# A hybrid attention and gMLP layer on eight cores: the order of its 168 weight items rebuilt

## The chip, the cores and the metric

One Trainium2 chip, all 8 of its cores. The time is device microseconds of the slowest core, the median of the runs. The time before is 734.42 us (3 runs, 731.73 to 735.86).

## What is computed

One layer of a decoder trunk for a prompt (512 tokens) and for 8 samples of 8 tokens, D_MODEL 2048. Cut to what matters:

```python
q, k, v, z_b, u, v_a, z_a, g_a, g_b = split(x @ w_in + b_in)       # 3 groups x 8 heads x 128 for q, k, v
for g, (window, dilation) in enumerate(((128, 1), (512, 4), (2048, 16))):
    o[g], lse[g] = dilated_attention(rope(q[g]), rope(k[g]), v[g]) # sample tokens also read cached k, v
o_b = merge(o, softmax(lse))
y_b = o_b * silu(z_b)
v_n = layer_norm(gelu(v_a))
y_a = gelu(u) * (tril(w_s) @ v_n + b_s) * silu(z_a)                # chunks of 128
merged = sigmoid(g_a) * (y_a @ w_o_a) + sigmoid(g_b) * (y_b @ w_o_b)
y = layer_norm(alpha * x + merged @ w_out)                         # also out: new k, v and v_n of the samples
```

## The kernel before, in words

Each core has 72 rows of its own (64 of the prompt, 8 of a sample) and computes k, v and v_a for the further tokens that its rows read: 424 token columns in all. All cores stream the same weights. They come as 168 **items** of 1 MB, each in two halves of 512 KB, in the order of the list `ITEMS`. The order is written by hand: eight **frames** of 18 items, one for each head (`frame_items`), each with the nine q, k and v blocks of the head and nine or so others out of `REST_OF_FRAME`; then 24 items for branch B (`ob`) and the output (`out`).

An item passes four engines, each of which goes through the list in its own loop over n. SP issues its two halves into a ring of three items. ScalarE rounds a half to the upper part `wh` (L685). VectorE subtracts to get the lower part `wl` (L385, "the split"). TensorE multiplies with both. ScalarE and VectorE work three items ahead of TensorE (`LEAD`), so at item n they wait for, round and split item n + 3, and the ring holds up to three more behind that; SP waits for the split of item n - 3 before it issues item n.

How long TensorE works on an item depends on its columns. Wide items are k and v of group 0 (392 columns) and `va` (264); k and v of the other groups have 136 to the part, q, `zb`, `u`, `za` have 72. `gate`, `oa`, `ob` and `out` items have the 72 rows as the stationary side and 512 columns: twelve matmuls an item. Weights are 1 MB for each of them.

After an item, ScalarE copies its sum out of PSUM (`put`, with Gelu for `va`), VectorE adds the upper part (`add_upper`), and turns q and k by their position (`turn_by_position`: two `rot`, one `stc`, one sum), between the two splits of its loop's step. TensorE takes a buffer again when it has been read.

A head's attention is a chain of steps, each at an item of the frame: **scores** on TensorE at item 8 of the frame (they wait for all six q and k turned and for the head's cached k and v), the mask and maximum on VectorE at 8, exp on ScalarE at 9, the scaling at 10, the turn of V (transposes, `("v", ...)` in `TURNS`) at 11, that of the weights P at 13, the product with V (**pv**, L630) at 15. The head's cached k and v (448 KB each) are issued by SP ahead of item 9 of the frame, into one buffer, after the pv of the head before. Its new k and v are stored six items after the turn of V.

The gMLP values `va` are transposed one item after they are computed. VectorE takes the statistics of the first half at `AT_STATS[0]`, and at item 53, the last of frame 2, those of the second half, followed there by the first row tile's normalisation, after a square root on ScalarE; the other two tiles follow four items later. The **mix** (`tril(w_s) @ v_n`, 48 small matmuls, L590) is one step of frame 4, at item 79. GpSimd loads and masks `wst` for it (L466), after item 17, and loads the bias rows of the gates once v_n is done.

In the end, `ob` items alternate with `out` items: BRANCH_B[0:4], OUT[0], BRANCH_B[4:6], OUT[1], BRANCH_B[6:8], OUT[2], OUT[3]. When both items of an `ob` sum are done, VectorE merges (L974) and TensorE transposes the merged rows (step "m"), at the item after the sum's last. The rows of x, ln_g and ln_b (576 KB each) are loaded by SP ahead of item 137, into columns of the x tile that no wide item reads any more, in pieces of 512 bytes. `residual` uses x from item 164 on, the last VectorE part (L1055, L1060) ln_g and ln_b.

Items named below, old list: frame 0 is items 0 to 17, frame 1 18 to 35, frame 5 90 to 107, frame 7 126 to 143; `ob` and `out` are 144 to 167.

Of the kernel before, what the change touches and what calls it, by code (L numbers as in the profile page):

```python
# [102 lines left out]
ITEMS += BRANCH_B[0:4] + OUT[0] + BRANCH_B[4:6] + OUT[1] + BRANCH_B[6:8] + OUT[2] + OUT[3]  # L103
# [82 lines left out]
def head_at(n, pos):  # L186

    f, off = divmod(n - pos, FRAME)
    return f if off == 0 and 0 <= f < HEADS else None
# [3 lines left out]
SHAPES = [(POS_PV - 1, "zb", 0, 0, 4), (FRAME + POS_PV - 1, "zb", 0, 4, 8), (item_no("u", 0, 7) + 2, "u", 0, 0, 8),  # L193
# [42 lines left out]
def build(nc, x_t, x_rows, w_items, bias_t, bias_gates, cache_k, cache_v, w_st, bs_rows, ln_v_g, ln_v_b, ln_g, ln_b,  # L236
# [3 lines left out]
    with ExitStack() as ctx:  # L240
# [36 lines left out]
        qT, kT, vT, vK = sb("qT", GROUPS, ROWS), sb("kT", NEW), sb("vT", NEW), sb("vK", NEW_TILES, P)  # L277
# [28 lines left out]
        x_places = at(x_at, "x_places", KB, 2, TOK)  # L306
        xres, lng, lnb = (x_places[:, :, part, REST_AT + i * P:REST_AT + (i + 1) * P] for part, i in ((0, 0), (0, 1), (1, 0)))
# [514 lines left out]
        def _(dve):  # L822
# [360 lines left out]
```

## Time and profile before

| | |
|---|---|
| median of the runs | 734.42 us (731.73 to 735.86) |
| span of the profiled execution, slowest core (core 5) | 729.1 us |
| spans of the eight cores | 716.0 to 729.1 us |
| TensorE busy (PE) | 666.3 us, 91% |
| VectorE (DVE), ScalarE (ACT), GpSimd (POOL) busy | 541.8, 463.8, 13.8 us |
| DMA | 196.50 MB, mean 270 GB/s |
| mean granted clock of TensorE, core 5 | 0.954 |

How to read it: one execution was profiled, on all cores; the rows are of the slowest one. Its span goes from the first to the last instruction; the time of a run is taken from outside, so the two are set side by side and the difference between them is carried as it stands. Busy shares are means over stages that have different limits. The granted clock is 1.0 at 2.4 GHz and 0.5 at 1.2 GHz.

### The profile page before, as it was taken

To read this page: it belongs to the slowest core of one execution; us is meant where nothing else is said; L and a number is where in the kernel's file an instruction comes from. 1 tells how busy PE (TensorE), PEld (TensorE's weight loads), DVE (VectorE), ACT (ScalarE), POOL (GpSimd) and SP (SyncE) were. 2 spreads that over 40 slices of the span, in tenths; PEclk is the share of its full clock that TensorE was granted. 3 is DMA by queue.
4 is the path that set the end of the run, shared out by engine and by line. 5 is a ranking of instruction groups with operands and counts; after the bars stand their busy time and mean duration, and the time that the engine had idled before them with its cause. 6 is when DMAs were issued, how large, how long until landed. Compare 5 with 4: busy or idle time off the path is not lost.

```text
span 729.1 us, 12664 instructions; the slowest of 8 cores (716.0 to 729.1 us)
## 1 busy us (share of the span) xinstructions
PE 666.3 (91%) x5024; PEld 541.9 (74%) x5024; DVE 541.8 (74%) x773; ACT 463.8 (64%) x584; POOL 13.8 (2%) x19
## 2 busy tenths in 40 slices
PE   3796999899999999979999999999999994988893
PEld 2595998789999999768986689669867972645451
DVE  3686767776688679787784778978887864788888
ACT  5653875478465965486643855886577544876762
POOL 0000012000000000000000000000000000000000
PEclk9987999989999999979998999999999997999997
DMA  8999999999679896999695999998999899999991
GB/s 254 290 244 268 248 302 288 269 297 282 199 230 308 227 307 179 302 261 311 208 336 173 242 323 268 318 292 268 309 294 300 259 253 253 296 296 322 302 341 58
DMA packets 63710, 196.50 MB, mean 270 GB/s; under 512 B 12996, under 2 KB 16452, under 8 KB 63508
## 3 DMA queue, kind: packets, MB, share of 16 engines
q1 hardware_dynamic: 62580, 191.13, 86.6%
q0 software_dynamic: 1072, 4.57, 2.2%
q8 instruction: 40, 0.66, 0.3%
q14 instruction: 18, 0.15, 0.1%
HBM read 193.28 MB, written 2.39 MB: 268 GB/s over the span
## 4 chain that ended last, share of the span: by engine, by line
PE 58%; DMA 17%; DVE 11%; ACT 5%; issue 5%; SPq 3%; DVEq 0%; ACTq 0%
PE acc L491 21%; DMA ring<-in_w_items 17%; PE acc L496 11%; PE acc L493 6%; DVE wl L385 5%; ACT wh L685 4%; PE acc L527 3%; PE acc L528 3%; PE acc L529 3%; PE score L630 3%; PE score L590 1%; SPq L400 1%; DVE rot L884 1%; PE score L618 1%; PE score L613 1%
## 5 line engine op out<-in xcount | busy, mean ns | idle before, releaser
L385 DVE TENSOR_TENSOR wl<-ring,wh 128x1024 bf16<-128x1024 f32 x336 | 404.0, 1222 | 139.0 <-ACT wh L685 136.5
L685 ACT ACTIVATE wh<-ring 128x1024 fp32r<-128x1024 f32 x336 | 346.2, 1053 | 154.6 <-DMA ring<-in_w_items 129.3
L491 PE MATMUL acc<-xhl,wh 128*128 128x144 f32 (+3 forms) x1664 | 319.2, 304 | 22.2 <-DVE wl L385 16.3
L491 PEld LDWEIGHTS acc<-xhl,wh 128*128 128x128 f32 x1664 | 239.3, 193 | 34.5 <-DVE wl L385 14.9
L496 PE MATMUL acc<-xb,wl 128*128 128x72 bf16 (+3 forms) x1664 | 149.2, 234 | 0.0
L493 PE MATMUL acc<-xhl,wh 128*128 128x392 f32 (+1 forms) x384 | 122.2, 330 | 0.0
L496 PEld LDWEIGHTS acc<-xb,wl 128*128 128x128 bf16 x1664 | 94.0, 99 | 24.6 <-issue 5.9
L527 PE MATMUL acc<-wh,xhl 128*72 128x512 f32 x128 | 74.8, 585 | 9.7 <-DVE wl L385 9.7
L493 PEld LDWEIGHTS acc<-xhl,wh 128*128 128x128 f32 x384 | 74.5, 194 | 0.1
L528 PE MATMUL acc<-wh,xhl 128*72 128x512 f32 x128 | 52.1, 407 | 0.0
L529 PE MATMUL acc<-wl,xb 128*72 128x512 bf16 x128 | 50.2, 392 | 0.0
L527 PE MATMUL score<-wh,xhl 128*72 128x512 f32 x64 | 37.6, 588 | 0.4 <-DVE wl L385 0.3
L527 PEld LDWEIGHTS acc<-wh,xhl 128*72 128x72 f32 x128 | 19.1, 150 | 24.4 <-DVE wl L385 10.5
L707 ACT ACTIVATE st<-acc,bias 128x72 f32<-128x72 f32 (+1 forms) x40 | 13.6, 341 | 24.4 <-PE acc L496 22.4
L884 DVE TENSOR_TENSOR rot<-st,sin 64x72 f32<-64x72 f32 (+2 forms) x48 | 18.3, 382 | 13.3 <-ACT st L704 12.0
L528 PE MATMUL score<-wh,xhl 128*72 128x512 f32 x64 | 25.7, 402 | 0.0
L528 PEld LDWEIGHTS acc<-wh,xhl 128*72 128x72 f32 x128 | 19.3, 150 | 8.5 <-issue 1.3
L529 PE MATMUL score<-wl,xb 128*72 128x512 bf16 x64 | 24.7, 386 | 0.0
L529 PE MATMUL acc<-wl,y 128*72 128x512 bf16 x64 | 24.2, 378 | 0.0
L529 PEld LDWEIGHTS acc<-wl,xb 128*72 128x72 bf16 x128 | 14.7, 115 | 12.4 <-issue 1.7
L527 PE MATMUL acc<-wh,y1hl 128*72 128x512 f32 x32 | 18.3, 572 | 2.9 <-DVE y1hl L385 2.9
L704 ACT ACTIVATE vT<-acc,bias 128x392 f32<-128x392 f32 x8 | 4.7, 589 | 21.8 <-PE acc L496 21.8
(132 smaller groups left out, 531.5 us busy)
## 6 DMA issues: line engine op xcount, KB each, us to landing
ring<-in_w_items SPq DMA_DIRECT2D x336, 512.0 KB, 7.1
cK<-in_cache_k SPq DMA_DIRECT2D x8, 448.0 KB, 7.5
cV<-in_cache_v SPq DMA_DIRECT2D x8, 448.0 KB, 8.3
xw<-in_x_t SPq DMA_DIRECT2D x8, 424.0 KB, 10.8
gates<-in_bias_gates POOLq DMA_DIRECT2D x2, 576.0 KB, 8.2
out_k<-kT SPq DMA_DIRECT2D x24, 36.0 KB, 5.6
out_v<-vT SPq DMA_DIRECT2D x24, 36.0 KB, 4.6
wst<-in_w_st POOLq DMA_DIRECT2D x1, 864.0 KB, 11.0
```

Of the source, the lines that this page charges most:

```text
L385: return nc.vector.tensor_tensor(out, src, hi.bitcast(F32), ALU.subtract)
L400: sp.dma_start(ring[:, n % RING, half], w_items[n, :, half]).then_inc(w_loaded[n % RING][half], 16)
L491: mm(out, wh[:, slot, kk], upper(k), start=k == 0, stop=False)
L493: mm(out, wh[:, slot, kk], low(k), start=False, stop=False)
L496: last = mm(out[:, 0:x1.shape[-1]], wl[:, slot, kk], x1, start=False, stop=half == 1 and kk == HK - 1)
L527: mm(out, high_low(t, 0), upper, start=first and t == 0, stop=False)
L528: mm(out, high_low(t, 1), upper, start=False, stop=False)
L529: end = mm(out, short(t), rest, start=False, stop=last and t == QUAD - 1)
L630: last = mm(score[:, 0, 0:ROWS], value, pT[0:keys, t], start=t == 0, stop=t == tiles - 1)
L685: go(wh[:, s % HALVES], ring[:, n % RING, half], ACT.Copy).then_inc(w_round, 1)
L707: go(place_of(n), sums(n)[:, size:2 * size], ACT.Identity, bias=bias[:, cb:cb + 1]).then_inc(lower_put, 1)
L884: links.mark(v.tensor_tensor(rot[top, 0:size], src[bottom], sin[bottom, cols], ALU.mult))
```

## The change

- **Order in a frame.** Old: k0, k1, q1, k2, v0, q2, q0, v1, rest[0], v2, rest[1:] (in frame 0, v0 ahead of k2). New: k0, k1, q1, k2, q2, q0, v1, rest[0], **scores**, v0, v2, rest[1:]. Frame 0 has an order of its own: k0, v0, k1, q1, va0, k2, q2, q0, v1, va1, **scores**, zb0, v2, zb1, va2, zb2, zb3, va3, u0.
- **The others.** The eight `va` lie at 4, 9, 13, 16 of frame 0, 7, 12, 15 of frame 1 and 7 of frame 2 (before: two in frame 0, three each in frames 1 and 2). rest[0] is `va` in frames 1 and 2 and a `gate` item from frame 3 on.
- **Steps.** scores, exp, norm, v, p, pv stand at 9, 9, 10, 12, 14, 16 of frame 0 and 7, 7, 8, 10, 12, 14 of the others (before 8, 9, 10, 11, 13, 15).
- **Statistics.** First half at item 18, second half with square root and first tile at item 45 (the tenth of frame 2), the other tiles at 49.
- **Mix.** One group of six matmuls after each of the items 71 to 78; VectorE adds after the fourth and the eighth.
- **q0 of each head** (`LAST_Q`) is turned ahead of both splits of its step.
- **Tail.** BRANCH_B[0:6], OUT[0], BRANCH_B[6:8], OUT[1], OUT[2], OUT[3]; the "m" step two items after the sum's last.
- **Row loads.** x rows by GpSimd's queue into the place of qT, kT, vT, vK, after the last pv and all stores of k and v; ln_g and ln_b by SP after the last weights, into the place of the caches. All three are contiguous in a partition now.
- SP's place for the caches (ahead of item 9 of a frame) stays.

The diff, cut:

```diff
 REST_OF_FRAME = [
-    ZB[0:4] + VA[0:1] + U[0:2] + VA[1:2] + U[2:3], ZB[4:8] + VA[2:3] + U[3:4] + VA[3:4] + U[4:5] + VA[4:5],
-    VA[5:6] + U[5:8] + VA[6:7] + ZA[0:2] + VA[7:8] + ZA[2:3],
+    VA[0:2] + ZB[0:2] + VA[2:3] + ZB[2:4] + VA[3:4] + U[0:1], VA[4:5] + U[1:3] + VA[5:6] + U[3:4] + ZB[4:5] + VA[6:7] + ZB[5:7],
+    VA[7:8] + ZB[7:8] + U[4:8] + ZA[0:3],
...
-    first = [k(0), k(1), q(1), v(0), k(2)] if f == 0 else [k(0), k(1), q(1), k(2), v(0)]
-    return first + [q(2), q(0), v(1), rest[0], v(2)] + rest[1:]
+    if f == 0:
+        return [k(0), v(0), k(1), q(1), rest[0], k(2), q(2), q(0), v(1), rest[1], rest[2], v(2)] + rest[3:]
+    return [k(0), k(1), q(1), k(2), q(2), q(0), v(1), rest[0], v(0), v(2)] + rest[1:]
...
-ITEMS += BRANCH_B[0:4] + OUT[0] + BRANCH_B[4:6] + OUT[1] + BRANCH_B[6:8] + OUT[2] + OUT[3]
+ITEMS += BRANCH_B[0:6] + OUT[0] + BRANCH_B[6:8] + OUT[1] + OUT[2] + OUT[3]
...
-POS_SCORE, POS_EXP, POS_NORM, POS_PTURN, POS_VTURN, POS_PV = 8, 9, 10, 13, 11, 15
-AT_STATS = (item_no("va", 0, 3) + 2, FRAME * (LAST_VA + 1) - 1)
+STEPS = ("score", "exp", "norm", "v", "p", "pv")
+STEP_AT = {step: [FRAME * f + pos for f, pos in enumerate((first,) + (later,) * (HEADS - 1))]
+           for step, first, later in zip(STEPS, (9, 9, 10, 12, 14, 16), (7, 7, 8, 10, 12, 14))}
+AT_STATS = (item_no("va", 0, 3) + 2, item_no("va", 0, 7) + 2)
...
-AT_MIX = FRAME * MIX_FRAME + 7
-AT_YA = AT_MIX + 6
-AT_YB = FRAME * (HEADS - 1) + POS_PV + 1
+MIX_FROM = FRAME * MIX_FRAME - 1
+AT_MIX = (MIX_FROM + 3, MIX_FROM + 7)
+AT_YA = AT_MIX[1] + 6
+AT_YB = STEP_AT["pv"][HEADS - 1] + 1
+LAST_Q = [item_no("q", 0, f) for f in range(HEADS)]
...
-    if ITEMS[_n - 1][0] == "ob" and last_of_sum(_n - 1):
-        TURNS += [(_n, "m", ITEMS[_n - 1][2])]
+    if ITEMS[_n - 2][0] == "ob" and last_of_sum(_n - 2):
+        TURNS += [(_n, "m", ITEMS[_n - 2][2])]
...
+        xres, = shared(head_at_byte, ("xres", KB, P))
+        lng, lnb = shared(attend_at, ("lng", KB, P), ("lnb", KB, P))
...
-                if n == WIDE[-1] + 1 + RING + LEAD:
-                    sp.wait_ge(acc_done, WIDE[-1] + 1)
-                    sp.dma_start(xres[0:ROWS], x_rows).then_inc(rows_in, 16)
-                    sp.dma_start(lng[0:ROWS], ln_g.broadcast_to([ROWS, KB, P])).then_inc(rows_in, 16)
-                    sp.dma_start(lnb[0:ROWS], ln_b.broadcast_to([ROWS, KB, P])).then_inc(rows_in, 16)
                 weights(n)
+            sp.wait_ge(pv_done, HEADS)
+            sp.dma_start(lng[0:ROWS], ln_g.broadcast_to([ROWS, KB, P])).then_inc(ln_in, 16)
+            sp.dma_start(lnb[0:ROWS], ln_b.broadcast_to([ROWS, KB, P])).then_inc(ln_in, 16)
...
+            pool.wait_ge(pv_done, HEADS)
+            pool.wait_ge(k_stored, 16 * GROUPS * HEADS)
+            pool.wait_ge(v_stored, 16 * GROUPS * HEADS)
+            pool.dma_start(xres[0:ROWS], x_rows).then_inc(rows_in, 16)
...
+            def mix_group(g):
+                if g == 0:
+                    pe.wait_ge(v_norm, VA_TILES)
+                    pe.wait_ge(wst_masked, 1)
+                i = turn_no("mix", g // 4)
+                bank = turn_bank(i) if g % 4 == 0 else bank_of(i)
+                col = g % 4 * ROWS
+                for t in range(VA_TILES):
+                    rows = min(P, VA_N - t * P)
+                    last = mm(bank[:, col:col + ROWS], vN[0:rows, t, g * P:(g + 1) * P], wst[0:rows, t, g],
+                              start=t == 0, stop=t == VA_TILES - 1)
+                return last
...
+                if MIX_FROM <= n < MIX_FROM + 8 and n not in AT_MIX:
+                    mix_group(n - MIX_FROM)
...
+                if n in LAST_Q:
+                    turn_by_position(n)
...
-                    if half == 0 and kind in ("q", "k"):
+                    if half == 0 and kind in ("q", "k") and n not in LAST_Q:
                         turn_by_position(n)
...
-                if n == AT_MIX:
-                    gate_mixed(turn_no("mix", 0))
-                    gate_mixed(turn_no("mix", 1))
+                if n in AT_MIX:
+                    gate_mixed(turn_no("mix", AT_MIX.index(n)))
...
+            dve.wait_ge(ln_in, 32)
```

## Rows read from the trace of the kernel before

**Rows 1.** The page's first part: busy us, share of the span, instructions.

```profile
...
PE 666.3 (91%) x5024; PEld 541.9 (74%) x5024; DVE 541.8 (74%) x773; ACT 463.8 (64%) x584; POOL 13.8 (2%) x19
```

**Rows 2.** Waits: engine, line, releaser: us in total, times, longest us.

```profile
...
PE score L613 <- DVE qT L892: 10.9, 4, 6.5
...
PE acc L527 <- DVE wl L385: 9.7, 1, 9.7
...
PE score L597 <- DVE gates L974: 5.1, 2, 3.2
...
PE acc L527 <- DVE y1hl L385: 2.9, 1, 2.9
```

**Rows 3.** Stretches: length; busy PE, PEld, DVE, ACT, POOL; granted clock, DMA share, GB/s.

```profile
...
140.00:160.00 20.00, 16.85 (x156) 14.28 (x155) 13.39 (x26) 13.02 (x16) 0.00 (x0) 0.83 1.00 305
...
280.00:300.00 20.00, 19.32 (x174) 17.42 (x174) 19.41 (x33) 11.30 (x15) 1.65 (x3) 1.00 0.88 262
300.00:320.00 20.00, 14.85 (x112) 12.13 (x111) 14.19 (x28) 10.94 (x13) 0.00 (x0) 0.86 0.97 292
320.00:340.00 20.00, 20.00 (x176) 16.74 (x176) 14.54 (x15) 14.94 (x22) 0.00 (x0) 0.88 0.96 269
...
380.00:400.00 20.00, 20.00 (x96) 14.25 (x96) 9.88 (x19) 5.68 (x7) 0.57 (x1) 0.76 0.60 198
...
600.00:620.00 20.00, 10.30 (x53) 6.43 (x51) 8.83 (x17) 8.02 (x10) 0.00 (x0) 0.74 0.90 247
```

**Rows 4.** Chain that ended last, before scores 0: start, us, what.

```profile
...
47.50 15.60 DMA ring<-in_w_items
```

**Rows 5.** Timeline of TensorE, frame 5: start, us, line, operation, names.

```profile
...
439.60 0.42 PE L491 MATMUL acc<-xhl,wh 128*128 128x392 f32 x1
...
447.96 1.15 PE L491 MATMUL acc<-xhl,wh 128*128 128x144 f32 x8
...
454.38 1.24 PE L491 MATMUL acc<-xhl,wh 128*128 128x272 f32 x8
...
458.77 0.88 PE L613 MATMUL score<-kT,qT 128*72 128x392 f32 x2
```

**Rows 6.** Timeline of VectorE, frame 5.

```profile
...
445.42 2.35 DVE L385 TENSOR_TENSOR wl<-ring,wh 128x1024 bf16<-128x1024 f32 x2
```

**Rows 7.** Cache values of a head: issue in frame 5; landing times of all eight.

```profile
...
443.71 0.52 SPq L422 DMA_DIRECT2D cV<-in_cache_v  x1
...
DMA to landing us min/median/max: 8.0/8.3/10.9
```

**Rows 8.** Timelines of GpSimd and VectorE around 120 us.

```profile
...
119.57 4.60 POOL L466 TENSOR_TENSOR wst<-wst,gmask 128x1728 f32<-128x1728 f32 x1 [11.17 <-DMA gmask<-in_c_gmask]
...
120.44 3.89 DVE L884 TENSOR_TENSOR rot<-st,sin 64x136 f32<-64x136 f32 x1
124.36 0.29 DVE L885 TENSOR_TENSOR rot<-st,sin 64x136 f32<-64x136 f32 x1
```

**Rows 9.** Timeline of VectorE: statistics, and the split after normalisation of tile 0.

```profile
...
268.59 1.86 DVE L928 BATCH_NORM_STATS2 vstat<-vN 128x6 f32<-128x512 f32 x3
...
274.06 1.22 DVE L385 TENSOR_TENSOR wl<-ring,wh 128x1024 bf16<-128x1024 f32 x1
```

**Rows 10.** Timeline of TensorE: the mix.

```profile
...
375.62 10.66 PE L590 MATMUL score<-wst,vN 128*128 128x72 f32 x48
```

**Rows 11.** Timeline of SyncE in frame 7: issues of the row loads.

```profile
...
588.10 0.97 SPq L434 DMA_DIRECT2D x_places<-in_x_rows  x1
...
593.24 5.76 SPq L436 DMA_DIRECT2D x_places<-in_ln_b  x1
```

**Rows 12.** Stretches after the row loads and in the tail.

```profile
...
600.00:605.00 5.00, 4.49 (x32) 3.00 (x29) 1.82 (x2) 0.30 (x1) 0.00 (x0) 1.00 0.97 167
653.00:673.00 20.00, 18.09 (x84) 10.46 (x83) 16.24 (x16) 13.57 (x16) 0.00 (x0) 1.00 0.99 326
```

**Rows 13.** Timeline of VectorE: first use of ln_g.

```profile
...
721.02 1.41 DVE L1055 SCALAR_TENSOR_TENSOR gates<-gates,rmv,x_places 72x512 f32<-72x512 f32 x2
```

More of the change, by code:

```diff
@@ L172, in cols_of, with head_at @@
     return HALF_COLS if kind == "va" else KEY_COLS[g] if kind in "kv" else OWN_COLS
-POS_SCORE, POS_EXP, POS_NORM, POS_PTURN, POS_VTURN, POS_PV = 8, 9, 10, 13, 11, 15
-AT_STATS = (item_no("va", 0, 3) + 2, FRAME * (LAST_VA + 1) - 1)
+STEPS = ("score", "exp", "norm", "v", "p", "pv")
+STEP_AT = {step: [FRAME * f + pos for f, pos in enumerate((first,) + (later,) * (HEADS - 1))]
+           for step, first, later in zip(STEPS, (9, 9, 10, 12, 14, 16), (7, 7, 8, 10, 12, 14))}
+AT_STATS = (item_no("va", 0, 3) + 2, item_no("va", 0, 7) + 2)
 AT_SQRT = AT_STATS[1]
 AT_NORM = (AT_SQRT, AT_SQRT + 4, AT_SQRT + 4)
-AT_MIX = FRAME * MIX_FRAME + 7
-AT_YA = AT_MIX + 6
-AT_YB = FRAME * (HEADS - 1) + POS_PV + 1
[L186 to L193, printed above, removed]
+MIX_FROM = FRAME * MIX_FRAME - 1
[3 more added lines that the diff above has]
+LAST_Q = [item_no("q", 0, f) for f in range(HEADS)]
+def head_at(n, step, later=0):
+    return next((f for f in range(HEADS) if STEP_AT[step][f] + later == n), None)
+SHAPES = [(STEP_AT["pv"][0], "zb", 0, 0, 4), (item_no("zb", 0, 7) + 2, "zb", 0, 4, 8), (item_no("u", 0, 7) + 2, "u", 0, 0, 8),
           (item_no("za", 0, 7) + 2, "za", 0, 0, 8), (item_no("gate", 0, 3, 3) + 2, "gate", 0, 0, 4),
@@ L205 @@
 for _n in range(N_ALL):
-    if (_f := head_at(_n, POS_VTURN)) is not None:
+    if (_f := head_at(_n, "v")) is not None:
         TURNS += [(_n, "v", (_f, 0)), (_n, "v", (_f, 1))]
-    if (_f := head_at(_n, POS_PTURN)) is not None:
+    if (_f := head_at(_n, "p")) is not None:
         TURNS += [(_n, "p", (_f, 0)), (_n, "p", (_f, 1))]
@@ L276, in build @@
         st, rot, stc = sb("st", 2, KEY_N[0]), sb("rot", KEY_N[0]), sb("stc", KEY_N[0])
-        qT, kT, vT, vK = sb("qT", GROUPS, ROWS), sb("kT", NEW), sb("vT", NEW), sb("vK", NEW_TILES, P)
+        head_places = ("qT", GROUPS, ROWS), ("kT", NEW), ("vT", NEW), ("vK", NEW_TILES, P)
+        head_at_byte = take(sum(size_of(*shape) for _, *shape in head_places))
+        qT, kT, vT, vK = shared(head_at_byte, *head_places)
         attend_at = take(2 * size_of(CACHED) + size_of(KEYS) + size_of(NEW_TILES + CACHE_TILES, ROWS))
@@ L581, in turn_task @@
                 if what == "mix":
-                    pe.wait_ge(v_norm, VA_TILES)
-                    pe.wait_ge(wst_masked, 1)
-                    bank = turn_bank(i)
-                    for g in range(4 * which, 4 * which + 4):
-                        col = (g - 4 * which) * ROWS
-                        for t in range(VA_TILES):
-                            rows = min(P, VA_N - t * P)
-                            last = mm(bank[:, col:col + ROWS], vN[0:rows, t, g * P:(g + 1) * P], wst[0:rows, t, g],
-                                      start=t == 0, stop=t == VA_TILES - 1)
+                    last = mix_group(4 * which + 3)
                 if what == "m":
@@ L659, in _ @@
                     task += 1
-                if (f := head_at(n, POS_SCORE)) is not None:
+                if (f := head_at(n, "score")) is not None:
                     scores(f)
-                if (f := head_at(n, POS_PV)) is not None:
+                if (f := head_at(n, "pv")) is not None:
                     weigh_values(f)
@@ L806, in _ @@
                         shape(i)
-                if (f := head_at(n, POS_EXP)) is not None:
+                if (f := head_at(n, "exp")) is not None:
                     exponentials(f)
-                if (f := head_at(n, POS_NORM)) is not None:
+                if (f := head_at(n, "norm")) is not None:
                     scale_weights(f)
```

19 lines of the change are left out of this document (9 added, 10 removed).

## The prediction

> **What bounds the kernel now.** I read the page's first part, then the waits of TensorE, then stretches of 20 us with their granted clock, then the timelines of the places that these name. TensorE is busy for 666.3 of 729.1 us [rows 1]; so an edit is worth what it does to the 62.8 us in which TensorE stands, and to the time it works at the lower clock. The reader is to see in [rows 2] that few pauses carry it: 6.5 us ahead of the scores of head 0 (the q that they need is turned on VectorE behind a split whose weights are late), 9.7 us in one piece for weights in frame 7, 5.1 and 2.9 us in the tail for the merged rows and for branch B. In [rows 3] the long pauses have a shadow: a stretch at 0.83 spent 2 x 0.17 x 20 = 6.8 us at 1.2 GHz and the rest at 2.4. The stretch 380 to 400 is at 0.76 with TensorE busy throughout: that is the mix, 48 small matmuls in one piece. Between these places TensorE hardly pauses, with the weights' DMA close behind it, and the last 100 us go at the pace of the DMA.
>
> **Frame 0.** Four instead of two wide blocks stand ahead of scores 0. Before, TensorE ran dry because the weights of item 9 took 15.6 us to come, behind the caches [rows 4]. They come no earlier now: caches and mask move the same bytes at the same place. But TensorE has more to do until then: a wide block of 264 columns is 8.36 us x 264/392 = 5.6 us (8.36 for the 392 columns of v0, 439.60 to 447.96 in [rows 5]). It is then item 9 itself that waits, some 4.5 us, and runs half of its matmuls at the lower clock. I count 3 us more work done by 77 us, and 2 us given back at the turn of V, since exp now stands at the scores' own item and ScalarE copies v2 behind it. Gain 1; bounds -1 and +9 (the whole pause and its shadow).
>
> **Frame 5, the pattern for frames 3 to 7.** V0 covered 8.36 us in the middle of seven short items. Scores began at 458.77 [rows 5]; without v0 ahead of them TensorE could begin at 450.4. Three things are then late:
> (a) VectorE. It turns k0, k1, q1 and k2 and splits for each; in this run it has no pause, and the second split for v1 is out at 446.6 (the first of the two from 445.42, [rows 6]). TensorE took it at 454.38 [rows 5] and now wants it at 446.0. Behind it come the turn of q2 and two more splits, 1.2 us each. Together 1.2 us of standing.
> (b) The caches. They are issued where they were, between the same two items, in this frame at 443.7, and land in 8.0 to 10.9 us [rows 7]. In this frame cV took some 10.3, so 454.0. TensorE would stand from 450.4 to 454.0, 3.6 us, (a) included; with the shortest landing 1.3.
> (c) The turn of V. It stood two items behind v2's, now one. In between, mask, exp, scale and the copy of v2 follow each other on VectorE and ScalarE, and the mask stands behind the split of the item whose weights come after the caches'. By the same timelines I get 2.2 to 4 us. It overlaps with (b), so the larger one counts.
> Frames 3, 5 and 6: 3 us each, 9 in all; bounds 3.6 (only (a)) and 15. In frame 4 the mix groups lie in the short run, six of them ahead of the scores, and fill it: 0. Frame 7 is in the tail's term. Turning the last q ahead of its split takes two splits' less 1.2 us from the path to the scores; the caches end that path here, so I cost it at nothing, up to 1.2 a frame if they come early.
>
> **Frame 1.** GpSimd's multiply of wst takes 4.6 us, and VectorE's rotation beside it 3.89 us, its neighbour on as many elements 0.29 [rows 8]. It hit the run ahead of v0, which hid most of it. Now it hits seven short items, and the first v statistics, 1.9 us [rows 9], stand in the same run. VectorE is 5.5 us late on top of (a) to (c); TensorE stands 6.7 us in all, over 3 in one piece, with 3 for the clock: 9.7. Gone is the pause in 140 to 160: 3.15 us and 2.7 of clock (between 1.8 and 3.4 by 6.8 us at half rate, with and without the pause in it) [rows 3]. Net -3.8; bounds -8 (both delays paid in full, no pause gone) and +3.
> The Trainium skill (SBUF — State Buffer, Who interferes with whom) says that a VectorE instruction with two SBUF inputs and a GpSimd one that reads SBUF share an exclusive lock, the loser fully blocked. The trace agrees, with 3.89 us; had they shared the port's rate instead, the delay would be about half and this term -2.
>
> **Frame 2.** One wide block is left where three were, and the second statistics with the first normalisation move from the frame's last item to its tenth, with nine short items behind. They take VectorE 5.5 us, from 268.59 to 274.06 [rows 9]; two more tiles, 5.1 us, come four items later. TensorE has three split items ahead, about 9 us with the turns, so I find 3.4 and 2.1 us of standing and 2.5 of clock, and 0.9 at the turn of V: 8.9. Gone are the pauses of 280 to 320, 5.8 us, and their shadow to 340, 4.5 (10.4 us at half rate) [rows 3]: the bias rows' DMA now lies under k0 of frame 3. Net +1.4; bounds -4 and +8.
>
> **Mix.** It takes 10.66 us [rows 10], and the stretch 380 to 400 lost 0.24 x 20 = 4.8 us to the clock [rows 3]. Spread over eight items with full matmuls between, the groups give it no reason to fall. Gain 4.5; bounds 1 (the groups wait for bank or sum) and 4.8.
>
> **Rows and tail.** SP issues no weights from 588.10 to 599.00, for the three row loads [rows 11]. After that, in pieces of 512 bytes, the DMA makes 167 GB/s against 326 in the tail [rows 12]. All later landings move up by 10.9 us, plus 5 x (1 - 167/326) = 2.4, less the 0.59 MB of x rows that still come before the end, 1.8: 11.5. TensorE can follow: its own pauses there are 9.7 + 5.1 + 2.9 [rows 2] and some 2 of clock after the long one [rows 3]. The new order of the ob and out items, the m turns two items later and pv one earlier remove those that are not for weights. That I cost at nothing: the landings, 1.05 MB or 3.2 us an item, cover it, where TensorE works 18.09 x 12/84 = 2.6 us on one (12 matmuls an item, [rows 12]); if DMA had slack it would be up to 8. GpSimd's queue has nothing behind the x rows, and the first residual needs them more than 20 items later. The ln rows come behind the last weights, 1.18 MB or 3.6 us, contiguous. VectorE wants them at 721.02 [rows 13], after the last round, split, item, residual and variance, about 7 us past the last landing. Nothing; 3.6 without that cover. SP's stores of k and v, six DMAs a head, move an item with their step: nothing, the next head's writers are six items off. Bounds 5.4 (the bytes alone, 1.77 MB at 326 GB/s) and 15.
>
> **Sum.** 1 - 3.8 + 1.4 - 9 + 4.5 + 11.5 = 5.6 us less: 729.1 becomes 723.5. The median of the runs, 734.4, lies 5.3 above the profiled span, and I carry that over: 728.8.
>
> **Rivals.**
> Main case, 0.38: the sum; own range 723 to 733.
> Slower, 0.27: the pause at the scores, waiting for the caches, is long enough to drop the clock in frames 3, 5 and 6. For: the 3.15 us pause in 140 to 160 did so [rows 3] and the 2.9 us for branch B left the clock up, so 3.6 us is on the wrong side. Waits of 12 rather than 9 and three shadows of 2.7 make 11: 739.9. Against: VectorE's lag may split it in two. It decides (no gain left) once these cost 5.6 us more than my 9.
> Hidden, 0.17: the short runs do not starve, because caches land in 8 us and VectorE's lag is half of what I count; 9 becomes 1.5: 721.3.
> The rows give little, 0.18: DMA is as full without them, and the gain is their bytes, 5.4: 734.9. For: its share is 0.97 to 0.99 [rows 12]. Against: the 167 GB/s at that share.
> The Trainium skill (DMA: Bandwidth & Descriptors, Specifications) puts the least transfer for line rate at 512 bytes, which these pieces are; by it this rival holds. The trace differs, with 167 GB/s.
>
> **Numbers.** About 0.5%, 3.7 us, is what a measurement here tells from no change. Faster, 0.49: eight tenths of the main case, the hidden one, a little of the last. Same, 0.25: the rest of the main case, most of the last. Slower, 0.26: most of the second and the last's edge. Eight in ten: 715 (hidden, with frame 0 or the tail near its upper bound) to 742 (slower, with frame 1 toward its lower).
>
> **What would show it.** Right: no pause over 2 us between items 134 and 144; full clock through the mix; in frames 3, 5 and 6 a pause of 1.5 to 4 us ahead of the scores, or at the turn of V; in frame 1 one over 3 us at q2 or q0. Wrong: frames 3 to 7 without a pause; the lower clock near 220, 290 or 440; the last VectorE part held by the ln rows; DMA under 300 GB/s in the tail.

## The result, and the profile after

The changed kernel takes 749.25 us in the median of 4 runs (746.72 to 757.46), the kernel before 734.28 on the same chip (731.73 to 735.86). The ratio is 1.0214, with an interval of 1.0168 to 1.0259: slower by 15 us, though the interval leaves open whether by more or less than 2%. The forecast was 728.8 us, its range 715 to 742. Here and below, ratios and their intervals leave out executions in which the cores of one die ran longer at a lower granted clock than the others; the medians in us take in all, so the two can differ a little.

The page of the kernel after, first part and the granted clock in 40 slices of 18.7 us, on its slowest core (core 6, as in every row of the kernel after below). It answers to [rows 1]:

```profile
span 746.1 us, 12664 instructions; the slowest of 8 cores (723.2 to 746.1 us)
...
PE 677.3 (91%) x5024; PEld 553.5 (74%) x5024; DVE 541.2 (73%) x773; ACT 467.0 (63%) x585; POOL 13.6 (2%) x20
...
PEclk9999899799999758999999999999999999999997
```

The same matmuls keep TensorE busy 11 us longer, and one place sticks out in the clock line, around 260 us. Stretches (length; busy PE, PEld, DVE, ACT, POOL; granted clock, DMA share, GB/s), to be held against [rows 3, 12]:

```profile
120.00:140.00 20.00, 18.69 (x174) 17.53 (x172) 17.07 (x30) 10.83 (x14) 3.88 (x1) 0.84 0.87 232
...
240.00:260.00 20.00, 16.19 (x175) 15.88 (x175) 16.95 (x26) 17.40 (x29) 0.00 (x0) 0.83 0.57 155
260.00:280.00 20.00, 20.00 (x126) 19.73 (x126) 13.52 (x16) 7.97 (x12) 1.65 (x3) 0.50 0.89 268
280.00:290.00 10.00, 10.00 (x57) 9.36 (x57) 4.96 (x5) 5.84 (x8) 0.00 (x0) 0.64 0.93 297
...
380.00:400.00 20.00, 17.41 (x118) 13.92 (x118) 16.55 (x34) 9.94 (x11) 0.57 (x1) 0.91 1.02 309
...
620.00:625.00 5.00, 5.00 (x38) 3.56 (x36) 2.91 (x4) 5.00 (x7) 0.00 (x0) 1.00 0.45 152
...
640.00:660.00 20.00, 15.42 (x68) 8.26 (x67) 12.77 (x14) 14.04 (x15) 0.52 (x1) 1.00 0.97 284
660.00:680.00 20.00, 17.37 (x82) 9.70 (x81) 17.42 (x20) 11.68 (x15) 0.00 (x0) 1.00 0.95 266
```

From 260 to 280 TensorE works without any pause, at 1.2 GHz. At 620 to 625 the DMA is at half its share while TensorE works; behind it the tail goes at 266 to 284 GB/s, where it made 326 before.

To see where time went I took, on each of the eight cores, the start of the first matmul of every frame (k0) and of the tail (item 144), and the median over the cores. Each column is a frame's length in us; "tail" ends with the last matmul, "rest" is what follows it.

```
                        f0    f1    f2    f3    f4    f5    f6    f7   tail  rest
before                 93.4  81.6  76.9  76.2  80.1  68.0  68.0  81.0  74.4  11.1
after                  99.8  82.3  86.3  71.8  76.5  70.4  71.2  70.9  83.9  11.4
```

Two gMLP-value items have moved from frame 2 to frame 0. Each takes 3.4 us more than the 72-column item in its place (5.98 against 2.57) and 0.45 for its turns, 7.7 in all, so frame 0 gains 1.3 on its own account (99.8 less 7.7 is 92.1), and frame 2 loses 17.1: without these two items it should take 69.2, and it takes 86.3. Frame 7 gives 10.1 back and the tail takes 9.5 of it.

**Frame 2.** TensorE around 250 us (start, us, line, operation; the bracket is the wait ahead of it):

```profile
249.18 1.09 PE L501 MATMUL acc<-xhl,wh 128*128 128x144 f32 x8
...
250.39 1.01 PE L581 MATMUL score<-ident,sc 72*128 72x72 f32 x13
254.79 1.95 PE L501 MATMUL acc<-xhl,wh 128*128 128x144 f32 x8 [3.39 <-DVE wl L392]
...
266.82 3.26 PE L645 MATMUL score<-pT,cV 128*128 128x72 f32 x14
```

and VectorE in the same place:

```profile
247.81 1.86 DVE L945 BATCH_NORM_STATS2 vstat<-vN 128x6 f32<-128x512 f32 x3
...
250.76 1.28 DVE L962 SCALAR_TENSOR_TENSOR vN<-vN,vmv,lnvg 128x1024 f32<-128x1024 f32 x1
252.08 1.28 DVE L964 SCALAR_TENSOR_TENSOR vN<-vN,vmv,lnvb 128x1024 f32<-128x1024 f32 x1
...
253.43 2.35 DVE L392 TENSOR_TENSOR wl<-ring,wh 128x1024 bf16<-128x1024 f32 x2
```

The statistics and the normalisation, moved to item 45, stand ahead of the split that item 49 needs. The pause is 3.39 us on this core and 2.0 to 3.39 on the eight; the prediction had 3.4. What it had not is what follows: eight matmuls of 144 columns take 1.95 us where they took 1.09, and it stays so for 34.1 us on this core, 27.3 to 34.1 on all eight, through items 49 to 53 (4.74 us each where such an item takes 2.57) and the weighing of the values, until the 392-column k0 of frame 3 runs. The low stretches of the kernel before lasted at most 13.7 us.

**Frames 5 and 7.** Waits of TensorE, first from 430 to 470 us (the whole of frame 5's waits), then from 647 us to the end:

```profile
PE acc L501 <- DVE st L878: 2.1, 2, 1.1
```

```profile
PE score L537 <- DVE wl L392: 9.8, 11, 1.8
PE acc L537 <- DVE wl L392: 5.0, 4, 2.0
```

Frame 5 has two waits of about 1 us, at q0 and at v1, for VectorE's `add_upper` of an earlier item, and the clock stays up. The 9.7 us wait in frame 7 [rows 2] is gone; in its place the tail has fifteen short waits for split weights, 14.8 us in all. In the kernel before, the same view from 645 us on has, beside the waits for the merged rows [rows 2], a single one:

```profile
PE score L527 <- DVE wl L385: 0.3, 1, 0.3
```

### The profile page after: what moved, and what is told of

Same layout as the page of the kernel before. It is cut to its first block, busy times and chain, and to the rows that moved or that the text cites. A ratio compares the mean times of both kernels' runs of the same rounds, so it can differ in the third digit from the quotient of the medians.

```text
span 746.1 us, 12664 instructions; the slowest of 8 cores (723.2 to 746.1 us)
## 1 busy us (share of the span) xinstructions
PE 677.3 (91%) x5024; PEld 553.5 (74%) x5024; DVE 541.2 (73%) x773; ACT 467.0 (63%) x585; POOL 13.6 (2%) x20
## 4 chain that ended last, share of the span: by engine, by line
PE 48%; DMA 20%; DVE 14%; issue 10%; ACT 6%; SPq 2%; DVEq 0%; ACTq 0%
DMA ring<-in_w_items 20%; PE acc L501 15%; PE acc L506 9%; PE acc L503 6%; DVE wl L392 6%; ACT wh L702 4%; PE score L645 3%; PE acc L537 3%; PE acc L538 3%; PE acc L539 3%; DVE stc L903 1%; DVE rot L902 1%; DVE rot L901 1%; SPq L407 1%; DVE kT L909 1%
## 5 line engine op out<-in xcount | busy, mean ns | idle before, releaser
L501 PE MATMUL acc<-xhl,wh 128*128 128x144 f32 (+3 forms) x1664 | 331.3, 313 | 30.1 <-DVE wl L392 23.6
L501 PEld LDWEIGHTS acc<-xhl,wh 128*128 128x128 f32 x1664 | 250.3, 202 | 40.9 <-DVE wl L392 16.0
L506 PE MATMUL acc<-xb,wl 128*128 128x72 bf16 (+3 forms) x1664 | 152.7, 238 | 0.0
L503 PE MATMUL acc<-xhl,wh 128*128 128x392 f32 (+1 forms) x384 | 124.2, 334 | 0.0
L506 PEld LDWEIGHTS acc<-xb,wl 128*128 128x128 bf16 x1664 | 96.9, 102 | 24.6 <-issue 5.4
L503 PEld LDWEIGHTS acc<-xhl,wh 128*128 128x128 f32 x384 | 76.3, 199 | 1.7 <-issue 1.7
L537 PE MATMUL acc<-wh,xhl 128*72 128x512 f32 x128 | 71.8, 561 | 0.6 <-DVE wl L392 0.6
L538 PE MATMUL acc<-wh,xhl 128*72 128x512 f32 x128 | 50.6, 396 | 0.0
L537 PE MATMUL score<-wh,xhl 128*72 128x512 f32 x64 | 35.4, 553 | 9.8 <-DVE wl L392 9.8
L724 ACT ACTIVATE st<-acc,bias 128x72 f32<-128x72 f32 (+1 forms) x40 | 13.5, 337 | 23.0 <-PE acc L506 20.7
L901 DVE TENSOR_TENSOR rot<-st,sin 64x72 f32<-64x72 f32 (+2 forms) x48 | 16.2, 337 | 14.7 <-ACT st L721 13.4
L787 ACT ACTIVATE sc<-sc,small 72x1560 f32<-72x1560 f32 x8 | 12.8, 1598 | 20.7 <-DVE small L927 20.7
L538 PE MATMUL score<-wh,xhl 128*72 128x512 f32 x64 | 25.1, 393 | 0.0
L537 PEld LDWEIGHTS score<-wh,xhl 128*72 128x72 f32 x64 | 9.1, 141 | 21.0 <-DVE wl L392 14.1
## 6 DMA issues: line engine op xcount, KB each, us to landing
xw<-in_x_t SPq DMA_DIRECT2D x8, 424.0 KB, 10.7
gates<-in_bias_gates POOLq DMA_DIRECT2D x2, 576.0 KB, 10.1
```

The costliest lines, as they stand in the source:

```text
L501: mm(out, wh[:, slot, kk], upper(k), start=k == 0, stop=False)
L503: mm(out, wh[:, slot, kk], low(k), start=False, stop=False)
L506: last = mm(out[:, 0:x1.shape[-1]], wl[:, slot, kk], x1, start=False, stop=half == 1 and kk == HK - 1)
L537: mm(out, high_low(t, 0), upper, start=first and t == 0, stop=False)
L538: mm(out, high_low(t, 1), upper, start=False, stop=False)
L724: go(place_of(n), sums(n)[:, size:2 * size], ACT.Identity, bias=bias[:, cb:cb + 1]).then_inc(lower_put, 1)
```

## The experiments

Each ratio is to the kernel before, run beside it on the same chip: runs 1 to 4 on one chip, 5 to 8 and 12 on a second, 9 to 11 on a third. Frame lengths are medians of eight cores in the profiled execution, as above.

**1. The statistics back at the end of frame 2.**

```
-AT_STATS = (item_no("va", 0, 3) + 2, item_no("va", 0, 7) + 2)
+AT_STATS = (item_no("va", 0, 3) + 2, FRAME * 3 - 1)
```

> The changed kernel with one thing back: the second statistics, the square root and the normalisation stand at item 53 (and 57), the last of frame 2, ahead of k0 of frame 3, as before the change. Theory A (the pause starts it): in the changed kernel VectorE's 5.5 us at item 45 make TensorE stand 3.4 us at item 48, and from there the clock is at its lower level for 27 to 34 us; without that pause the clock stays up, frame 2 falls from 86 to about 70 us, and the ratio to the kernel before falls from 1.021 to 0.998 to 1.003. Theory B (the short items do it by themselves, nine in a row with 72 columns): the lower level comes all the same, and the ratio stays at 1.015 or more. A pause of about 1 to 3 us may come back in frame 3.

740.84 us, ratio 1.0074 (1.0036 to 1.0112): 1.4 of the 2.1% come back, which lies between the two theories' ratios. The frames are plainer. Frame 2 takes 69.7 on six cores, which stand nowhere for more than 0.5 us in it, and there the clock stays up through the same 72-column items, so theory B, that these items do it by themselves, falls. The other two stand 0.62 and 0.69 us behind item 50, for the turn of the weights P, and show 17 to 21 us at the half clock. Frame 3 takes 79.9, 8 more than in the changed kernel, and that is why the ratio misses theory A's. Stretches on core 5:

```profile
240.00:260.00 20.00, 20.00 (x259) 19.85 (x257) 16.46 (x22) 17.56 (x28) 0.00 (x0) 1.00 0.94 310
260.00:280.00 20.00, 18.57 (x165) 16.74 (x161) 17.56 (x29) 13.99 (x19) 0.00 (x0) 1.00 0.76 231
280.00:300.00 20.00, 13.84 (x103) 10.50 (x104) 19.41 (x35) 8.48 (x11) 1.65 (x3) 0.91 0.87 263
```

The same VectorE work now makes a longer pause, 4.6 us in one piece at the end of frame 3's short run (a wait of 0.6 us stands one item ahead of it), and the clock is down for 3.4 us only, 3.4 to 6.8 on the eight cores: a gate item with 512 columns and v0 with 392 come next. Here the longer pause, ahead of long matmuls, was cheaper than the shorter one ahead of 72-column items.

**2. Gate items in the shadow.** Statistics left at item 45; two gate items stand at 51 and 52 in place of two za items.

```
-    VA[7:8] + ZB[7:8] + U[4:8] + ZA[0:3],
-    GATE_A[0:1] + ZA[3:5] + GATE_A[1:2] + ZA[5:7] + GATE_A[2:3] + ZA[7:8] + GATE_A[3:4], GATE_A[4:13],
+    VA[7:8] + ZB[7:8] + U[4:8] + GATE_A[0:2] + ZA[0:1],
+    ZA[1:4] + GATE_A[2:3] + ZA[4:8] + GATE_A[3:4], GATE_A[4:13],
```

> The changed kernel, with two gate items (512 columns moving) in the places of za0 and za1 in frame 2, items 51 and 52; the za items go to frame 3 for them. The pause at item 48 stays. Theory A (the short items keep the clock down once it has fallen): it rises at item 51 or 52, not at k0 of frame 3; the lower level lasts 15 to 20 us instead of 27 to 34, the ratio to the kernel before is about 1.010. Theory B (the length of the lower level does not hang on what follows): still about 30 us, ratio 1.02. Either way frame 3 has fewer gate items and VectorE has more to do there, which may cost 1 to 3 us.

744.93 us, 1.0123 (1.0062 to 1.0184). Core 1, to be read against the same stretches of the kernel after:

```profile
240.00:260.00 20.00, 16.53 (x162) 16.27 (x162) 16.48 (x26) 16.03 (x26) 0.00 (x0) 0.72 0.73 187
260.00:280.00 20.00, 20.00 (x113) 15.99 (x110) 15.40 (x16) 10.85 (x12) 1.65 (x3) 0.77 0.94 297
```

The pause is the same 3.39 us at the same item (2.0 to 3.39 on the eight cores, as in the changed kernel), and the clock is down for 13.7 to 20.5 us on the eight instead of 27 to 34: it comes back within the gate items. So in this place the length of the shadow is set by what runs in it, and not by the pause.

**3 and 4. The rows.** First the changed kernel with the three row loads back in SyncE's queue ahead of item 141's weights, then the kernel before with the loads moved as in the change and nothing else.

```
+                if n == WIDE[-1] + 1 + RING + LEAD:
+                    sp.wait_ge(acc_done, WIDE[-1] + 1)
+                    sp.dma_start(xres[0:ROWS], x_rows).then_inc(rows_in, 16)
...
-            pool.wait_ge(pv_done, HEADS)
...
-            pool.dma_start(xres[0:ROWS], x_rows).then_inc(rows_in, 16)
```

> The changed kernel with the loads of the x, ln_g and ln_b rows back on SP in frame 7 (ahead of item 141, in pieces of 512 bytes). By my prediction's term they cost 11.5 us there: ratio to the kernel before 1.037. Rival (what the move gains up to item 137 is lost again before the end, because the wide v0 of head 7 now stands right ahead of the tail and the DMA stops in front of a full ring): putting them back costs 0 to 4 us, ratio 1.02 to 1.027.

> The kernel before with only the row loads moved (x rows by GpSimd after the last pv, ln rows by SP after the last weights, contiguous). My prediction's term: 11.5 us less, ratio 0.984; the pause of 6 to 10 us at item 136 is gone and later landings come 10 us earlier. Rival (the tail takes it back: DMA is slower or the waits for branch B and the merged rows take its place): 0 to 4 us less, ratio 0.995 to 1.0.

In the new order 749.99 us, 1.0194 (1.0145 to 1.0243): by the times the row move is worth nothing there that can be told from 0. In the old order 728.51 us, 0.9877 (0.9831 to 0.9922), 9 us; the prediction's term of 11.5 would have been 0.984. The profiles give frame 7 and tail together, and how long after the start of k0 of frame 7 item 144, the tail's first, has landed:

```
                          frame 7 + tail     item 144 landed
old order, rows unmoved    81.0 + 74.4            74.6
old order, rows moved      71.5 + 77.5            65.1    (run 4)
new order, rows unmoved    84.4 + 74.8            76.2    (run 3)
new order, rows moved      70.9 + 83.9            70.0    (the change)
```

By these the move is worth 6.4 us in the old order and 4.4 in the new one, and the new order costs 3.8 with the rows unmoved and 5.8 with them moved. So the move is good in both, and the new order takes most of its worth away.

**5. The mix alone**, on the kernel before.

```
-AT_MIX = FRAME * MIX_FRAME + 7
+MIX_FROM = FRAME * MIX_FRAME - 1
+AT_MIX = (MIX_FROM + 3, MIX_FROM + 7)
...
+                if MIX_FROM <= n < MIX_FROM + 8 and n not in AT_MIX:
+                    mix_group(n - MIX_FROM)
```

> The kernel before with one part of the change: the mix is worked as eight groups of matmuls behind items 71 to 78 with two turns, at 74 and 78, in place of two turns at item 79. Theory A (the sum of the prediction): the 10.66 us wait of the mix at item 79 and the half clock behind it go away, 4.5 us, a ratio of 0.994 (bounds 0.989 to 0.999), and frame 4 falls from 80.1 to about 75 us. Rival B (the pause is only spread): the groups wait in smaller pieces, frame 4 stays within 1.5 us of 80.1 and the ratio within 0.002 of 1.000.

726.75 us, 0.9929 (0.9905 to 0.9953). Frame 4 falls from 80.1 to 74.6, with the clock up, where [rows 3] has 0.76:

```profile
380.00:400.00 20.00, 20.00 (x131) 14.22 (x130) 16.45 (x30) 14.00 (x17) 0.57 (x1) 1.00 0.92 263
```

The expectation spoke of a wait of 10.66 us that goes away; [rows 10] shows 10.66 us of matmuls, and the saving is their half clock alone.

**6. Rows and tail**: the kernel of run 4 with the changed tail.

```
-ITEMS += BRANCH_B[0:4] + OUT[0] + BRANCH_B[4:6] + OUT[1] + BRANCH_B[6:8] + OUT[2] + OUT[3]
+ITEMS += BRANCH_B[0:6] + OUT[0] + BRANCH_B[6:8] + OUT[1] + OUT[2] + OUT[3]
...
-    if ITEMS[_n - 1][0] == "ob" and last_of_sum(_n - 1):
+    if ITEMS[_n - 2][0] == "ob" and last_of_sum(_n - 2):
```

> The kernel before with the rows moved (as in the run that moved them alone, ratio 0.9877) and with the tail's order and the merged turns of the change. Theory A (the loss of the changed kernel's tail, 83.9 us against 74.4, comes of the tail's own order): the tail here is 82 to 85 us, against 77.5 with the rows alone, and the ratio is 0.993 to 0.998. Rival B (it comes of what stands ahead of the tail, the late 512-column v0 item of frame 7 behind which the weight transfers stop): tail 76 to 79 us, ratio 0.985 to 0.990.

724.27 us, 0.9890 (0.9864 to 0.9917), against 0.9877 without the tail's order. The tail takes 79.3 us, against 77.5 in run 4 and 83.9 in the changed kernel. So the tail's order is at most 2 of the 9.5 us; 3 came with the moved rows, in exchange for 9.5 in frame 7, and the rest, 4 to 5 us, is left for what stands ahead of the tail, which run 8 tries.

**7. Old frames, new rest**: the kernel before with rows, tail, mix and the early turn of the last q.

```
+                if n in LAST_Q:
+                    turn_by_position(n)
```

> The kernel before with the rows moved, the tail's order, the mix in eight groups and the early turn of the last q; the item orders of the frames are the old ones. If the parts add (rows -1.2%, mix -0.5%, the others nothing): ratio 0.981 to 0.986, about 722 us. If the tail's order costs 5 us or more: 0.988 to 0.992. Frame 4 about 75 us, frames 5 and 6 68 us each.

719.89 us, 0.9813 (0.9778 to 0.9848), the lowest ratio of the study, though those of runs 11 and 12 can't be told from it, and faster than both kernels. Frame 4 takes 74.6, frames 5 and 6 68.0 each. Its page:

```profile
span 717.3 us, 12665 instructions; the slowest of 8 cores (705.1 to 717.3 us)
...
PE 664.0 (93%) x5024; PEld 541.6 (76%) x5024; DVE 542.1 (76%) x773; ACT 465.3 (65%) x584; POOL 13.6 (2%) x20
```

**8. The last v0 back.** The changed kernel with frame 7 alone in the old order (v0 at item 130, not 134; scores, turns and weighing at their old positions).

```
+    if f in (7,):
+        return [k(0), k(1), q(1), k(2), v(0), q(2), q(0), v(1), rest[0], v(2)] + rest[1:]
     return [k(0), k(1), q(1), k(2), q(2), q(0), v(1), rest[0], v(0), v(2)] + rest[1:]
```

> The changed kernel with the old item order and step positions in frame 7 alone, so that its 512-column v0 item is item 130 and not 134. Theory B (the late v0 stops the weight transfers shortly ahead of the tail, where nothing makes up for it): no fall of the DMA share below 0.6 at 610 to 625 us, frame 7 71 to 73 us, tail 76 to 79 us instead of 83.9, ratio to the kernel before 1.010 to 1.015 instead of 1.021. Rival A (the tail's order, or the number of bytes alone): frame 7 and tail together stay at 153 to 156 us, ratio 1.018 to 1.024.

736.92 us, 1.0068 (1.0035 to 1.0101), where the changed kernel has 1.0214. Waits of TensorE behind 647 us, and the stretches, on its slowest core (0):

```profile
PE score L542 <- DVE wl L397: 6.3, 11, 1.3
PE acc L542 <- DVE wl L397: 0.2, 1, 0.2
```

```profile
620.00:625.00 5.00, 5.00 (x27) 3.16 (x26) 3.07 (x4) 5.00 (x6) 0.00 (x0) 1.00 0.90 274
...
640.00:660.00 20.00, 17.32 (x81) 9.97 (x79) 16.09 (x17) 15.00 (x17) 0.00 (x0) 1.00 1.01 325
```

The waits for split weights fall from 14.8 to 6.5 us, the hole in the DMA is gone, frame 7 (71.0) and tail (78.4) take 149.4 instead of 154.8, all as theory B has it; the ratio lies below its range. The 5.4 us are half of the 10.7 by which the ratio fell; the rest isn't placed. (The v0 item has 392 columns, not the 512 of the expectations of runs 6 and 8.) How it goes, from the issues and landings of the ring's DMAs: SyncE may issue item n when VectorE has split item n - 3, and the split waits for the half buffers that TensorE is reading. While v0 of head 7 runs, 8.97 us, they are held. With v0 at item 134 a stop of 6.1 us falls between the issues of items 139 and 140 (616.22 and 622.28 us on core 6); with v0 at 130 these two are 1.7 us apart (core 0), and the longest stop, 4.8 us, lies in item 132's. Measured from the start of k0 of frame 7, item 144, the tail's first, has landed after 70.0 us in the changed kernel and after 64.7 with v0 back, medians of eight cores; TensorE starts on it 1.2 us later in the one and 6.4 in the other. The x rows probably make it worse, which no run separates: they leave 63 us behind the start of k0 in both kernels, and in the changed one item 144's two DMAs are then still under way (landing 10.6 and 13.5 us after issue on core 6), where in run 8 they have nearly landed (7.6 and 7.9 on core 0). From there on the DMA is the slower of the two, so what is lost ahead of the tail isn't made up.

**9. Early gMLP values alone**: the changed kernel with v0 in its old place in all frames from 1 on and the statistics at item 53; the diffs are those of runs 1 and 8, with (1, 2, ..., 7) for the frames.

> The changed kernel with the old order of the v0 items in all frames from 1 on and the statistics at item 53; what is left of the change beside rows, mix, tail and last q is that the eight gMLP-value items and v0 of frame 0 come earlier. Against the kernel that has rows, mix, tail and last q on the old orders (ratio 0.9813) it prices the early gMLP values: if frames 0 to 2 only exchange work, 0.980 to 0.984; by the traces, in which frames 0 to 3 of the changed kernel with the late statistics take 328.8 us against 328.1, likewise. Frames 5 and 6 fall back to 68.0 each from 70.4, and frame 7 with the tail to 149 us. If the late v0 items were a gain in frames 1 to 4, the ratio rises to 0.988 or more.

728.33 us, 0.9889 (0.9849 to 0.9928): a loss of 0.8% on run 7, where the expectation's main case had none; it used frames 0 to 3 of run 1, in which v0 is late in frame 2. Its other case, 0.988 or more if late v0 items are a gain in frames 1 to 4, has the number; the frames show such a gain in frame 2 alone (run 12), and a loss in frame 1 (79.4 here, 82.2 in run 1). Frames 5 and 6 are back at 68.0 and 68.5. Frames 0 and 1 take 98.4 and 79.4; frame 2 takes 78.4, not 69.2. Its reason is a pause for the turn of the weights ahead of the values, here on core 4 with the wait from 248 to 262 us and the stretches around it:

```profile
PE score L650 <- ACT pT L778: 2.0, 1, 2.0
```

```profile
240.00:260.00 20.00, 17.29 (x172) 16.73 (x171) 15.08 (x18) 16.54 (x25) 0.00 (x0) 0.85 0.84 245
260.00:280.00 20.00, 20.00 (x146) 18.59 (x146) 15.05 (x25) 11.98 (x16) 0.00 (x0) 0.81 0.69 228
```

Again 13.7 to 17.1 us at the half clock on every core, behind a pause of 2.0 us.

**10. Both causes undone**: the edits of runs 1 and 8 together.

> The changed kernel with two of its moves undone at once: the statistics and normalisation of the gMLP values at item 53 instead of 45 (alone: ratio 1.0074 against the changed kernel's 1.0214), and the old item order in frame 7 (alone: 1.0068). Theory A (two separate causes, the half clock in frame 2 and the late v0 item ahead of the tail): the gains add, 1.4% and 1.5%, ratio 0.990 to 0.996, frame 2 69.7 us, frame 7 and tail together 149 to 150 us. Rival B (both are one cause, an unlucky alignment of the eight cores that any change of order breaks up): the second undoing gives little more, ratio 1.003 to 1.010.

736.59 us, 1.0010 (0.9978 to 1.0043). Neither theory's numbers: the second undoing gives 0.6% beside the first and 1.5% alone. Each has a mechanism of its own in the traces of runs 1 and 8, but they don't add, and a part that the two have in common, as rival B has it, isn't excluded.

**11. Rows and mix only**, on the kernel before: the diffs of runs 4 and 5.

> The kernel before with the rows moved and the mix in eight groups only; the tail's order, the merged turns and the turn of the last q are the old ones. Alone the two gave 0.9877 and 0.9929. If they add, 0.9807 (0.977 to 0.984), about 718 us, and the tail's order is worth nothing beside the 0.9813 of the version that has it too. If the tail's order is a loss of 1 to 2 us, as the traces suggest (146.0 us for frame 7 and tail to the last item against 145.5), 0.979 to 0.981.

722.56 us, 0.9817 (0.9789 to 0.9844). The two add (0.9877 x 0.9929 = 0.9807), and the tail's order with the early turn of the last q is worth nothing (0.9813 in run 7).

**12. v0 late in frame 2 only**: run 9 with (1, 3, 4, 5, 6, 7) for the frames.

> The kernel that keeps the early gMLP values of frames 0 to 2, the rows, the mix, the tail and the last q, with the old v0 places in frames 1 and 3 to 7 and the statistics at item 53 (ratio 0.9889 with v0 old in frame 2 too); here v0 stands late in frame 2 alone. In that kernel frame 2 takes 78.4 us: a pause of 2.0 us after item 51 is followed by 13.7 to 17.1 us at the half clock. In the changed kernel with only the statistics moved, where v0 of frame 2 is late, that frame has 0.5 us of pauses on six of the eight cores and takes 69.7 us. Theory A (a short pause ahead of the 72-column items sets the price): frame 2 69.7 us, low clock gone from it on most cores, frame 3 79 to 80, ratio 0.976 to 0.981. Rival B (the pause goes elsewhere, as part of it did into frame 3 when the statistics alone were moved): frame 3 takes 83 us or more, ratio 0.984 to 0.989.

719.62 us, 0.9832 (0.9783 to 0.9880). Frame 2 takes 69.7 on five cores, 70.0, 71.5 and 79.2 on the others, frame 3 81.6. Core 1, without the low stretch, and core 4, the one that kept it (behind 0.9 us of waiting for pT):

```profile
240.00:260.00 20.00, 20.00 (x207) 19.21 (x205) 12.67 (x15) 14.69 (x20) 0.00 (x0) 1.00 0.97 308
```

```profile
240.00:260.00 20.00, 19.06 (x185) 18.82 (x185) 13.68 (x18) 14.52 (x24) 0.00 (x0) 0.78 0.89 253
260.00:280.00 20.00, 20.00 (x127) 18.65 (x127) 14.67 (x22) 11.72 (x15) 0.00 (x0) 0.71 0.73 237
```

Of the 8.7 us of frame 2, 2.6 come again in frame 3: by the frames mostly theory A. The ratio lies between the two, and its step from run 9, 0.6%, is no larger than its uncertainty. Taking one part at a time, the runs make a ladder from the kernel before to the changed one, though not all on the same chip, and each rung is uncertain by 0.5 to 0.6%:

```
rows moved                               0.9877   (run 4)
+ mix in eight groups                    0.9817   (run 11)
+ tail's order, early turn of last q     0.9813   (run 7)
+ gMLP values early, in frames 0 to 2    0.9889   (run 9)
+ v0 late in frames 1 to 6               1.0010   (run 10)
+ statistics at item 45                  1.0068   (run 8)
+ v0 late in frame 7                     1.0214   (the change)
```

What a rung is worth depends on the order in which the parts are taken: the statistics at item 45 cost 0.6% here and 1.4% in run 1.

## Why the prediction was wrong

By its own terms, in us saved in the profiled executions (medians over cores; the gain that the text puts under frame 2 for the pauses of 280 to 340, 10.3 us, lies in frame 3 and is counted there):

```
                               forecast   measured
frame 0                          +1.0       +1.3
frame 1                          -3.8       -0.7
frame 2                          -8.9      -17.1
frame 3 (10.3 less 3)            +7.3       +4.4
frames 5 and 6                   -6.0       -5.6
mix, frame 4                     +4.5       +3.6
rows, frame 7, tail, rest       +11.5       +0.3
sum                              +5.6      -13.8
```

(The last term: frame 7 and tail take 155.4 before and 154.8 after, the rest 11.1 and 11.4.) These are medians over the cores; the slowest core's span grew by 17.0 us, and the 5.3 us that I carried from span to time were 3.2 after the change.

The sums lie 19.4 us apart, and two steps account for it, with 8.2 and 11.2; the others err by 3.1 us each at most and cancel.

**Frame 2, the term of the clock.** The place, the cause and the length of the first pause were right (3.4 us forecast, 2.0 to 3.39 measured). The second, 2.1, and the 0.9 at the turn of V hardly came: TensorE stands 3.3 us more in all, where I had 6.4. "2.5 of clock" was mis-sized: the half clock lasted 27 to 34 us, and what is left of the 17.1 for it is 13.8. I had taken a shadow from [rows 3], where it is short; here five items of 144 columns and the weighing of the values follow the pause. Run 1 shows that without the pause the clock stays up over these items, and run 2 that with gate items among them it is back after 13.7 to 20.5 us. The bound of -4 for the frame was drawn from delays alone, so the range missed it too. The list of what would prove the forecast wrong named the lower clock near 220, 290 and 440; it came at 253.

**Rows and tail, 11.5.** "All later landings move up by 10.9 us" and "TensorE can follow". In the old order run 4 gives 9 us by its ratio, 6.4 by frame 7 and tail: between the bounds of 5.4 and 15. The landings did move up, item 144's by 9.5 us, but TensorE gave 3.2 of it back in the tail. In the new order the move is worth 4.4 us by the frames (run 3), and the new order takes 3.8 of them. v0 of frame 7, which I had put "in the tail's term" and then costed there at nothing, stopped the weights for 6 us shortly ahead of the tail (with it back, run 8, the two take 5.4 us less), item 144's landing moved up by 4.6 us only (74.6 to 70.0), and the cover named for the new order, "the landings", was what had become late. The rival of the rows that give little was near the size (5.4 for the rows) from a wrong mechanism: not that the DMA was as full without them, but that it then stood.

The Trainium skill (DMA: Bandwidth & Descriptors, Specifications) puts the least transfer for line rate at 512 bytes, and by it the rows are worth their bytes, 5.4 us; run 4's 9 us by the times speaks against it, though the interval reaches down to 5.7, and its 6.4 by the profile doesn't decide.

**What held.** The mix: 4.5 forecast, 5.5 in frame 4 of run 5, 3.6 in the changed kernel. There the scores of head 4 wait 1.4 to 3.8 us until VectorE has read the second mix sum, which I had at 0:

```profile
PE score L628 <- DVE za L975: 2.6, 1, 2.6
```

Frames 5 and 6: 3 forecast, 2.4 and 3.2 measured, so the size holds, but not its makeup. The caches, called the last wait at 3.6 us, end the wait ahead of the scores in 12 of 24 cases (frames 3, 5 and 6 on eight cores), for 0.1 to 1.6 us; the scores then begin 0.1 us after cV has landed. The rest is VectorE's lag, in frame 5 two pieces of 1 us at q0 and v1, and the clock stays up in frames 5 and 6 on all cores. So the rival with a cache pause that drops the clock fell too; the slowdown it stood for came by another pause. Frame 0: the size was right (1.3 for 1), with some luck. Item 9 waits 4.4 to 5.3 us on four cores, as forecast (4.5), but on the other four TensorE stands 1.9 to 2.6 us at item 5 instead, for the turn of the first gMLP values, and the turn of V waits 1.3 to 4.7 us. Late v0 in frames 1 to 6 costs 1.2% by runs 9 and 10; in frame 2 it is no loss (run 12), so it is the others that cost. One profile each accounts for only part of that.

**Frame 1** lost 0.7, not 3.8. GpSimd's multiply and VectorE's rotation met once more:

```profile
120.49 3.88 POOL L471 TENSOR_TENSOR wst<-wst,gmask 128x1728 f32<-128x1728 f32 x1 [4.71 <-DMA gmask<-in_c_gmask]
```

```profile
122.80 2.00 DVE L901 TENSOR_TENSOR rot<-st,sin 64x392 f32<-64x392 f32 x1 [2.45 <-ACT st L721]
124.83 0.56 DVE L902 TENSOR_TENSOR rot<-st,sin 64x392 f32<-64x392 f32 x1
```

The rotation ends 0.4 us behind the multiply (124.37), much as in [rows 8], but VectorE was waiting for ScalarE during the multiply's first 2.3 us anyway, so the delay is 1.4 us (2.00 less 0.56), not 3.6. By the Trainium skill (SBUF — State Buffer, Who interferes with whom) the one that comes second is blocked until the other ends; the trace agrees, and so what it costs depends on how late the second comes. TensorE stands 1.0 to 1.4 us in one piece at q2, where I had over 3; the clock falls there on six of the eight cores (0.84 at 120 to 140 on core 6).

**Open.** Why the two causes together give 2.0% back and 2.9% singly (run 10), and where the half of run 8's gain lies that frame 7 and tail don't show. The slowest core of the changed kernel lies 13 us above the median core on average, in the kernel before 7 to 9; whether that spread comes of eight cores at the same memory was not tried.

## What to carry to other kernels

Price a pause by what stands behind it: ask which matmuls run until the clock is back, and measure a place ahead of wide ones for a pause that can't be avoided (here 3.4 to 6.8 us of half clock there, 27 to 34 ahead of narrow ones). A wide item also holds the buffers that its successors' transfers need, here for 9 us; place it where the queue has time to recover, not right ahead of a stretch that goes at the pace of the DMA. And test the parts of a reordering singly: here the rows and the mix were worth 1.8%, and four other parts cost 4.0%.

## What the runs showed of the hardware that was not expected

TensorE stayed at 1.2 GHz for 27.3 to 34.1 us with no pause at all, on all eight cores, working on matmuls of 72 and 144 columns; in the kernel before it came back within 13.7 us everywhere. A pause of 2.0 us (run 9, all cores), and on single cores pauses of 0.9 (run 12), 0.62 and 0.69 us (run 1), stood ahead of stretches of 13.7 to 20.5 us like it, while 4.6 us in run 1 was followed by 3.4 to 6.8. The length of the pause alone doesn't settle whether the clock falls: at the 1.0 to 1.4 us at q2 in frame 1 of the changed kernel it fell on six cores and not on the other two.
